# The last SwiGLU's up projection: 20 of its 22 tiles as seven quarter products, with weight sums made by accumulating DMAs

## The chip, the cores and the metric

The kernel runs on one core of one Trainium2 chip. The metric is the device time of one execution in microseconds (us). The engines are named PE (TensorE), DVE (VectorE), ACT (ScalarE), POOL (GpSimd) and SP (SyncE, which here only issues DMAs).

## The reference

The reference runs two transformer blocks over 512 tokens of 1024 channels in float32. The first mixes with a Fourier transform and a gated bidirectional scan and has a convolutional feed-forward part. The second has two layers: a retention mixer and a SwiGLU, then a short convolution mixer and a SwiGLU. Only the last SwiGLU is changed. With h the normalised and modulated activations (512 x 1024), it computes

```
hidden = silu(h @ w1) * (h @ w3)      # w1, w3: 1024 x 2816
x      = x + gate * (hidden @ w2)     # w2: 2816 x 1024
```

and a final RMS norm follows.

## The kernel before

**Split products.** Every large product is done in float32r with each operand split in two: `hi` (rounded to float32r) and `lo` (the rest). `three` (L446) issues three matmuls for one 128 x 128 weight tile: hi x hi, hi x lo, lo x hi, all at L451. Activations lie with channels on the partitions, so that one tile of a weight is the stationary operand and 512 tokens are the moving one.

**The weight stream.** All weights are 350 blocks of 512 KB (128 x 1024), in order of use. SP loads block n into `w_raw[n % 2]` (L907) once the low part of block n - 2 is made. ACT copies it to `w_hi` (L402, `split_hi`), DVE subtracts for `w_lo` (L410, `split_lo`); these are rings of four, and both work three blocks ahead: `split_hi` for block b makes block b + 3 and waits until PE is done with block b - 1. DVE counts `lo_ready`, PE counts `block_done`.

**Engine programs.** Each engine has its own instruction list, written out by hand in order or looped with a register (`Fori`), and semaphores join them. An engine that waits holds everything behind it in its list.

**The stage around the change.** A hidden tile (128 of the 2816 hidden channels) takes two blocks, one of w1 and one of w3, each 8 k tiles x 3 matmuls of 512 columns into one bank (`bx`, `by`). ACT applies silu to the first bank into `sw`, DVE multiplies by the second (L2047), ACT makes `hid_hi` (L1555), DVE `hid_lo` (L2051). The first two tiles are different: `first_tiles_pe` runs their four blocks in halves of 256 tokens, since the norm before (`transition_act`, `transition_dve`) delivers the halves of `hx_hi` and `hx_lo` one after the other. The other 20 tiles run in a loop of two tiles (`swiglu_pe`, `swiglu_act`, `swiglu_dve`). `hidden_down_pe` follows with 8 output tiles of 22 x 3 matmuls each, the last of them in halves (`ending_pe`).

**Retention and POOL.** POOL does some work for the first block's feed-forward part (low parts of weights, the gate product, `hid_lo`) and is then without work until the end. The retention mixer takes the time from about 830 to 1345 us; 128 further loads of 512 KB for the modulation (`ada_raw`, two buffers, issued by ACT) go beside the weights, up to the first SwiGLU.

Of the kernel before, what the change touches and what calls it, by code (L numbers as in the profile page):

```python
# [60 lines left out]
B_SD1 = B_SW1 + 2 * HT  # L61
N_BLOCKS = B_SD1 + HT

# [76 lines left out]
def program(nc, wstream, ada_kn, ada_nk, x_in, ctx1_in, ctx2_in, cols_in, crow_in, ident_in, masks_in,  # L140
            dft1_in, dft2_in, rope_in, dec_in, out):
    with ExitStack() as ctx:
# [25 lines left out]
        ada_raw = [sb(f"ada_raw{s}", [P, D]) for s in range(2)]  # L168
        r_crow = region(12 * KB)
# [20 lines left out]
        dft1 = sb("dft1", [P, 2 * P])  # L190
# [72 lines left out]

        r_a = r_arena
# [56 lines left out]
        dft1_landed, dft2_landed, masks_landed = sem("dft1_landed"), sem("dft2_landed"), sem("masks_landed")  # L321
# [24 lines left out]
        ctx2_landed, rope_landed, dec_landed = sem("ctx2_landed"), sem("rope_landed"), sem("dec_landed")  # L346
# [15 lines left out]
        act_scaled, dve_scaled = sem("act_scaled"), sem("dve_scaled")  # L362

# [29 lines left out]

        def split_hi(act, b):

            nb = b.plus(AHEAD)
            if nb.at >= N_BLOCKS:
                return
            act.wait_ge(raw_ready[nb.at % RAW], nb.loads())
            if nb.at >= RING:  # L400
                act.wait_ge(block_done, nb.count(1 - RING))
            nc.scalar.activation(w_hi[nb.at % RING][:], w_raw[nb.at % RAW][:], ACT.Copy).then_inc(hi_ready, 1)  # L402

        def split_lo(dve, b):
# [5 lines left out]
            nc.vector.tensor_tensor(w_lo[nb.at % RING][:], w_raw[nb.at % RAW][:],  # L410
# [157 lines left out]

        def transition_act(act, nm, job, shift, first_block, eps=eps_col, scale=None, extra=None, fourth=True):
# [10 lines left out]
            def hi(j, h):  # L580
                act.wait_ge(nm.scaled, nm.tiles + KT * h + j + 1)
                nc.scalar.activation(hx_hi[:, j, HALF[h]], tnorm[j % 2][:, HALF[h]], ACT.Identity, bias=shift(j))\  # L582
# [48 lines left out]
        def transition_dve(dve, nm, done, gate, gain, shift, first_block, late=lambda j: None, fourth=True):  # L631
# [6 lines left out]
            def scaled(j, h):  # L638
                if j >= 2:
                    dve.wait_ge(nm.lo, nm.tiles + KT * h + j - 1)  # L640
                nc.vector.scalar_tensor_tensor(out=tnorm[j % 2][:, HALF[h]], in0=res[:, j, HALF[h]], scalar=gain(j),  # L641
                                               in1=nm.rstd[:, HALF[h]], op0=ALU.mult, op1=ALU.mult).then_inc(nm.scaled, 1)

            def lo(j, h):
                dve.wait_ge(nm.scaled, nm.tiles + KT * h + j + 1)
                dve.wait_ge(nm.hi, nm.tiles + KT * h + j + 1)
                nc.vector.scalar_tensor_tensor(out=hx_lo[:, j, HALF[h]], in0=tnorm[j % 2][:, HALF[h]], scalar=shift(j),  # L647
# [136 lines left out]

        JX = {"gates": 0, "q": 8, "merge": 20, "up": 36, "ret": 80, "sw0": 80 + 10 * HEADS - 2}
        JX["cin"] = JX["sw0"] + HT
        JX["sw1"] = JX["cin"] + 16
        JX["end"] = JX["sw1"] + HT
# [6 lines left out]
        JY["sd1"] = JY["sw1"] + HT  # L795
# [62 lines left out]

        block = ctx.enter_context(nc.Block())
# [3 lines left out]
        def _(sp):  # L863
# [35 lines left out]
            sp.dma_start(dft1[:], dft1_in).then_inc(dft1_landed, 16)  # L899
            sp.dma_start(masks[:], masks_in).then_inc(masks_landed, 16)  # L900
            for row in (ROW_C2, ROW_CTX2):
                crow_load(row, crow_landed)
            with sp.Fori(1, N_BLOCKS // RAW - 1) as i:
                for s in range(RAW):
# [3 lines left out]
                        .then_inc(raw_ready[s], 16)  # L908
            def store(t, cut):
                sp.dma_start(out[t * P:(t + 1) * P, cut], out_tok[:, t, cut]).then_inc(out_stored, 16)  # L910
# [139 lines left out]
        def swiglu_pe(pe, first_block, jx, jy, nm):  # L1050
# [6 lines left out]
            with pe.Fori(0, HT // 2 - 1) as i:  # L1057
                for u in (2, 3):
                    for kind in range(2):
                        block_pe(pe, *job(i, u, kind))  # L1060
# [41 lines left out]
        def _(pe):  # L1102
# [210 lines left out]
            pe.wait_ge(dft1_landed, 16)  # L1313
# [209 lines left out]
            swiglu_pe(pe, B_SW1, JX["sw1"], JY["sw1"], nffn1)  # L1523
# [8 lines left out]
            hidden_down_pe(pe, B_SD1, JY["sd1"], sw_l[1], 0, None, none, lambda ct: out_turn_pe(ct - 1) if ct else None)  # L1532


        def swiglu_act(act, w, first_block, jx, jy, ada0_at):

            def two_tiles(i):
                for u in range(2):
                    b = Block(first_block + 2 * u, i, 4)
                    if u or not isinstance(i, int):  # L1540
# [5 lines left out]
                    opening = isinstance(i, int) and u == 0  # L1546
# [1306 lines left out]
```

## Time and profile before

| | us |
|---|---|
| median of 3 runs | 2272.06 |
| lowest, highest | 2271.41, 2272.27 |
| profiled execution: span, first to last instruction | 2270.2 |
| PE busy in it | 2252.1 |
| DVE, ACT, POOL busy | 1407.1, 828.0, 167.8 |
| bytes moved by DMA | 273.94 MB, mean 121 GB/s |

The profiled execution's own time is recorded as its span; the timed runs are other executions and have some 1.9 us more around it. Busy shares of PE are of modelled ends of pipelined matmuls, so the pace of products is read from the distance of starts. Times inside the execution are from the span's start.

### The profile page before, as it was taken

To read this page: it belongs to the slowest core of one execution; us is meant where nothing else is said; L and a number is where in the kernel's file an instruction comes from. 1 tells how busy PE (TensorE), PEld (TensorE's weight loads), DVE (VectorE), ACT (ScalarE), POOL (GpSimd) and SP (SyncE) were. 2 spreads that over 40 slices of the span, in tenths; PEclk is the share of its full clock that TensorE was granted. 3 is DMA by queue.
4 is the path that set the end of the run, shared out by engine and by line. 5 is a ranking of instruction groups with operands and counts; after the bars stand their busy time and mean duration, and the time that the engine had idled before them with its cause. 6 is when DMAs were issued, how large, how long until landed. Compare 5 with 4: busy or idle time off the path is not lost.

```text
span 2270.2 us, 30637 instructions
## 1 busy us (share of the span) xinstructions
PE 2252.1 (99%) x10984; PEld 1885.9 (83%) x10984; DVE 1407.1 (62%) x2155; ACT 828.0 (36%) x1175; POOL 167.8 (7%) x97
## 2 busy tenths in 40 slices
PE   9999999999999999999999999999999999999998
PEld 4888888888888898888888878888888889888887
DVE  5558766689999876755647477565436446333322
ACT  4534442355553343323233243222224224232222
POOL 0000000046764000000000000000000000000000
PEclk9999999999999999999999999999999999999999
DMA  8432115423234625232423226555432322322322
GB/s 314 158 130 75 63 62 179 149 75 102 92 108 147 218 67 164 76 121 75 134 96 108 96 78 211 192 191 194 133 102 75 106 98 75 111 92 95 99 93 75
DMA packets 74073, 273.94 MB, mean 121 GB/s; under 512 B 8192, under 2 KB 9088, under 8 KB 72832
## 3 DMA queue, kind: packets, MB, share of 16 engines
q1 hardware_dynamic: 54544, 199.74, 26.7%
q10 hardware_dynamic: 19440, 72.96, 9.7%
q8 instruction: 62, 1.02, 0.2%
q14 instruction: 27, 0.22, 0.0%
HBM read 270.57 MB, written 2.10 MB: 120 GB/s over the span
## 4 chain that ended last, share of the span: by engine, by line
PE 94%; DVE 3%; issue 1%; ACT 1%; DMA 1%; SPq 0%; DVEq 0%
PE bank L451 90%; PE bank L1250 1%; DMA res<-in_x 1%; DVE rstd L635 1%; DVE hx_lo L647 1%; PE bank L1332 0%; PE bank L1108 0%; DVE tnorm L641 0%; PE bank L1305 0%; ACT hx_hi L582 0%; DVE w_lo L410 0%; PE bank L1274 0%; DVE std L476 0%; DVE rt L2470 0%; PE bank L1247 0%
## 5 line engine op out<-in xcount | busy, mean ns | idle before, releaser
L451 PE MATMUL bank<-hx_hi,w_hi 128*128 128x512 f32 (+1 forms) x1936 | 733.5, 379 | 5.7 <-DVE hx_lo L647 4.9
L451 PE MATMUL bank<-hx_hi,w_lo 128*128 128x512 f32 (+1 forms) x1936 | 723.0, 373 | 0.0
L451 PE MATMUL bank<-hx_lo,w_hi 128*128 128x512 f32 (+1 forms) x1936 | 723.0, 373 | 0.0
L410 DVE TENSOR_TENSOR w_lo<-w_raw,w_hi 128x1024 fp32r<-128x1024 f32 x305 | 373.2, 1224 | 415.9 <-ACT w_hi L402 409.4
L402 ACT ACTIVATE w_hi<-w_raw 128x1024 fp32r<-128x1024 f32 x350 | 369.1, 1055 | 392.1 <-PE bank L451 338.4
L451 PEld LDWEIGHTS bank<-hx_hi,w_hi 128*128 128x128 f32 x1936 | 364.7, 188 | 73.6 <-issue 4.9
L451 PEld LDWEIGHTS bank<-hx_hi,w_lo 128*128 128x128 f32 x1936 | 364.4, 188 | 64.8
L451 PEld LDWEIGHTS bank<-hx_lo,w_hi 128*128 128x128 f32 x1936 | 364.7, 188 | 63.5 <-issue 1.4
L2399 DVE SCALAR_TENSOR_TENSOR bank<-zpad,cols,bank 128x512 f32<-128x512 f32 x352 | 232.1, 746 | 4.7 <-ACT bank L1827 4.6
L451 PE MATMUL bank<-hid_hi,w_hi 128*128 128x512 f32 (+1 forms) x594 | 218.5, 368 | 0.0
L451 PE MATMUL bank<-hid_hi,w_lo 128*128 128x512 f32 (+1 forms) x594 | 217.2, 366 | 0.0
L451 PE MATMUL bank<-hid_lo,w_hi 128*128 128x512 f32 (+1 forms) x594 | 217.1, 365 | 0.0
L432 DVE CUSTOM_DVE_ANT_0 ada_raw<-ada_raw,crow 128x1024 f32<-128x1024 f32 x128 | 157.1, 1227 | 0.2
L451 PEld LDWEIGHTS bank<-hid_hi,w_lo 128*128 128x128 f32 x594 | 112.0, 189 | 18.1
L451 PEld LDWEIGHTS bank<-hid_lo,w_hi 128*128 128x128 f32 x594 | 112.1, 189 | 18.0
L451 PEld LDWEIGHTS bank<-hid_hi,w_hi 128*128 128x128 f32 x594 | 112.0, 189 | 17.9
L2691 POOL TENSOR_TENSOR w_lo<-w_raw,w_hi 128x1024 fp32r<-128x1024 f32 x44 | 105.2, 2408 | 5.6 <-ACT w_hi L402 5.6
L1555 ACT ACTIVATE hid_hi<-sw 128x512 f32 (+1 forms) x44 | 27.8, 632 | 194.8 <-DVE sw L2047 194.8
L2047 DVE TENSOR_TENSOR sw<-sw,bank 128x512 f32<-128x512 f32 x44 | 30.2, 687 | 71.8 <-PE bank L451 71.8
L1549 ACT ACTIVATE sw<-bank 128x512 f32<-128x512 f32 x44 | 26.3, 597 | 110.2 <-PE bank L451 110.2
L451 PE MATMUL bank<-w_hi,hx_hi 128*128 128x512 f32 x160 | 62.3, 390 | 0.0
L451 PE MATMUL bank<-w_lo,hx_hi 128*128 128x512 f32 x160 | 62.3, 389 | 0.0
(327 smaller groups left out, 2780.3 us busy)
## 6 DMA issues: line engine op xcount, KB each, us to landing
w_raw<-in_wstream SPq DMA_DIRECT2D x350, 512.0 KB, 3.7
ada_raw<-in_ada_nk ACTq DMA_DIRECT2D x128, 512.0 KB, 3.9
ada_w<-in_ada_kn SPq DMA_DIRECT2D x5, 1024.0 KB, 18.0
dec<-in_dec ACTq DMA_DIRECT2D x4, 960.0 KB, 4.7
ada_w<-in_ada_kn SPq DMA_DIRECT2D x6, 512.0 KB, 7.1
res<-in_x SPq DMA_DIRECT2D x2, 1024.0 KB, 14.1
out_x<-out_tok SPq DMA_DIRECT2D x4, 448.0 KB, 3.0
crow<-in_crow SPq DMA_DIRECT2D x3, 512.0 KB, 8.2
```

The costliest lines, as they stand in the source:

```text
L402: nc.scalar.activation(w_hi[nb.at % RING][:], w_raw[nb.at % RAW][:], ACT.Copy).then_inc(hi_ready, 1)
L410: nc.vector.tensor_tensor(w_lo[nb.at % RING][:], w_raw[nb.at % RAW][:], w_hi[nb.at % RING][:].bitcast(F32), ALU.subtract).then_inc(lo_read ...
L432: nc.vector.tensor_tensor_reduce(w[:], w[:], crow[:, row, :], 1.0, 0.0, ALU.mult, ALU.add, ada_sum[:, a % 4:a % 4 + 1]).then_inc(ada_done, 1)
L451: ins = nc.tensor.matmul(out_ap, s, m, start=first and at == 0, stop=last and at == n - 1)
L635: nc.vector.reciprocal(nm.rstd[:, HALF[h]], nm.std[:, HALF[h]]).then_inc(nm.rec, 1)
L647: nc.vector.scalar_tensor_tensor(out=hx_lo[:, j, HALF[h]], in0=tnorm[j % 2][:, HALF[h]], scalar=shift(j), in1=hx_hi[:, j, HALF[h]].bitcast ...
L1250: ins = nc.tensor.matmul(dst, level_k[c % 2][:, h * P:(h + 1) * P], pair_halves(hq, c, r - 1, h), start=True, stop=True)
L1549: nc.scalar.activation(sw[u][:], bx[(jx + u) % 2][:], ACT.Silu).then_inc(x_free, 1)
L1555: nc.scalar.activation(hid_hi[:, bass.ds(i * 2 + u, 1), :].rearrange("p o n -> p (o n)"), sw[u][:], ACT.Copy).then_inc(sw_h[w], 1)
L2047: nc.vector.tensor_tensor(sw[u][:], sw[u][:], by[(jy + u) % 2][:], ALU.mult).then_inc(y_free, 1)
L2399: nc.vector.scalar_tensor_tensor(out=grid, in0=zpad[s][k][:, t // 3:t // 3 + ROWS, t % 3:t % 3 + GRID], scalar=cols[:, bass.ds(cw, 1)], in ...
L2691: nc.gpsimd.tensor_tensor(w_lo[nb.at % RING][:], w_raw[nb.at % RAW][:], w_hi[nb.at % RING][:].bitcast(F32), ALU.subtract).then_inc(lo_read ...
```

## The change

Two whole tiles (`TILEWISE`) are left as they were. Each of the other 20 is a "quad": the pair of weight tiles is seen as a 2 x 2 matrix (rows w1 and w3, columns even and odd k tiles), the activations as one of 2 x 2 (even and odd k tiles, first and second half of the tokens). The four quarter results come from seven quarter products (Winograd's form of Strassen's method), each of 4 k tiles x 3 matmuls of 256 columns.

Four products take sums of weights (`LOWER` = w21 + w22, `FIRST` = w11 + w21, `CROSS` = w11 + `LOWER`, `ALL` = w12 + `CROSS`), which POOL makes in HBM: per batch of up to 3 quads a copy from HBM to HBM and four accumulating DMAs, each step behind a wait. Four products take combinations of activations, which DVE and ACT make once, behind the two whole tiles (`sums_dve`, `combined_hi`, `combined_lo`). The norm ahead of the stage now keeps all its tiles in `t_norm` for that. The 20 x 2 blocks become 20 x 3.5, each of two quarter forms. From the first quad on, blocks go through four raw buffers (`w_raw` and the two of the modulation), with SP's loads written out singly. Results are joined from three banks per quad by one ACT copy and five DVE operations. Some DMA semaphores are merged to free others.

```diff
+TILEWISE = 2
+N_QUADS = HT - TILEWISE
+B_QUAD = B_SW1 + 2 * TILEWISE
+B_SD1 = B_QUAD + 7 * N_QUADS // 2
+PRODUCTS = [(W11, W22, CROSS, LOWER, FIRST, ALL, W12), (W11, CROSS, LOWER, FIRST, ALL, W22, W12)]
+SUM_BATCH = 3
+        quad_raw = w_raw + ada_raw
...
+        COMBINED = [0, 1, 3, 2]
...
+            sp.wait_ge(ada_done, 128)
+            sp.wait_ge(summed, SUMS_DONE)
+            for n in range(B_QUAD, N_BLOCKS):
+                slot, landed, _ = raw_at(Block(n))
+                sp.wait_ge(lo_ready, n - (RAW if n < B_QUAD + RAW else 2 * RAW) + 1)
...
+                sp.dma_start(slot[:], src).then_inc(landed, 16)
...
+        def sums_dve(dve):
...
+            nc.vector.tensor_tensor(t_shift[:], even, odd, ALU.subtract).then_inc(t_shifted, 1)
+            for n, (out_, a, b) in enumerate(((t1, x12, x11), (t2, x22, t1), (t3, x12, x22), (t4, x21, t2))):
+                if n in (1, 3):
+                    dve.wait_ge(t_sum, OPENED + n)
+                nc.vector.tensor_tensor(out_, a, b, ALU.subtract).then_inc(t_sum, 1)
+                yield
...
+        def quad_pe(pe, g):
...
+            of = {W11: (x11, bank_a, 0), CROSS: (t2, bank_a, 1), LOWER: (t1, bank_b, 0), FIRST: (t3, bank_b, 1),
+                  ALL: (x22, bank_c, 0), W22: (t4, bank_c, 1), W12: (x21, bank_a, 0)}
+            for n, form in enumerate(PRODUCTS[g % 2]):
...
+                if not second:
+                    pe.wait_ge(lo_ready, B_QUAD + b + 1)
+                if g == 0 and form in (CROSS, LOWER, FIRST, W22):
+                    pe.wait_ge(t_lo_ready, OPENED + {W22: 3, CROSS: 2, LOWER: 1, FIRST: 4}[form])
...
+                if form == W12:
+                    pe.wait_ge(q_mid, OPENED + g + 1)
+                for j in range(KT // 2):
+                    cut = slice(second * FORM + j * P, second * FORM + (j + 1) * P)
+                    xh, xl = x(j)
+                    for m, (w, mx) in enumerate(((w_hi[slot], xh), (w_hi[slot], xl), (w_lo[slot], xh))):
+                        ins = nc.tensor.matmul(dst[:, HALF[half]], w[:, cut], mx, start=opens and j == 0 and m == 0,
+                                               stop=j == KT // 2 - 1 and m == 2, skip_group_check=True)
...
+            swiglu_act(act, 1, B_SW1, JX["sw1"], JY["sw1"], None, TILEWISE, combinations_act)
+            if TILEWISE == 2:
+                combinations_act(1)
+            for g in range(N_QUADS):
+                at = list(windows(g))
+                split_hi(act, Block(B_QUAD + at[0]))
+                if g == 0:
+                    combined_hi(act, COMBINED[-1])
+                else:
+                    quad_silu_act(act, g - 1)
+                split_hi(act, Block(B_QUAD + at[1]))
+                if g >= 1:
+                    quad_hidden_hi(act, g - 1)
+                quad_first_act(act, g)
+                for b in at[2:]:
+                    split_hi(act, Block(B_QUAD + b))
...
+            def combinations_dve(n):
+                if n == 1:
+                    made_sums = sums_dve(dve)
+                    next(made_sums)
+                    next(made_sums)
+                    combined_lo(dve, COMBINED[0], 1)
+                    next(made_sums)
+                    next(made_sums)
+                    combined_lo(dve, COMBINED[1], 2)
+                    combined_lo(dve, COMBINED[2], 3)
+            swiglu_dve(dve, 1, B_SW1, JY["sw1"], None, TILEWISE, combinations_dve)
+            if TILEWISE == 2:
+                combinations_dve(1)
+            for g in range(N_QUADS):
+                at = list(windows(g))
+                split_lo(dve, Block(B_QUAD + at[0]))
+                if g == 0:
+                    combined_lo(dve, COMBINED[-1], 4)
+                else:
+                    quad_hidden_dve(dve, g - 1)
+                split_lo(dve, Block(B_QUAD + at[1]))
+                if g >= 1:
+                    quad_hidden_lo(dve, g - 1)
+                quad_mid_dve(dve, g)
+                split_lo(dve, Block(B_QUAD + at[2]))
+                quad_inner_dve(dve, g)
+                for b in at[3:]:
+                    split_lo(dve, Block(B_QUAD + b))
+                quad_outer_dve(dve, g)
...
+            done = 0
+            for at in range(0, N_QUADS, SUM_BATCH):
...
+                nc.gpsimd.dma_start(quad_sums[q].rearrange("q h p n -> p q h n"),
+                                    quad_first[q].rearrange("q h p n -> p q h n")).then_inc(summed, 16)
+                pool.wait_ge(summed, 16 * (done + 1))
+                nc.gpsimd.dma_start(lower, w22, accum_op=ALU.add).then_inc(summed, 16)
+                nc.gpsimd.dma_start(first, w21, accum_op=ALU.add).then_inc(summed, 16)
+                pool.wait_ge(summed, 16 * (done + 3))
+                nc.gpsimd.dma_start(cross, lower, accum_op=ALU.add).then_inc(summed, 16)
+                pool.wait_ge(summed, 16 * (done + 4))
+                nc.gpsimd.dma_start(every, cross, accum_op=ALU.add).then_inc(summed, 16)
+                done += 5
+                pool.wait_ge(summed, 16 * done)
```

`windows(g)` gives the blocks that end while quad g runs: four for even g, three for odd. `combined_lo` makes one low part: one DVE operation of 1024 elements for combinations 0 and 3, four of 256 for 1 and 2, whose modulation shift is a column of its own; `combined_hi` likewise on ACT. `quad_mid_dve` subtracts ACT's copy of one half of a bank from the other half.

## Rows read from the trace of the kernel before

**Rows 1.** The page: busy time of the engines; the chain by line.
```profile
PE 2252.1 (99%) x10984; PEld 1885.9 (83%) x10984; DVE 1407.1 (62%) x2155; ACT 828.0 (36%) x1175; POOL 167.8 (7%) x97
...
PE bank L451 90%; PE bank L1250 1%; DMA res<-in_x 1%; DVE rstd L635 1%; DVE hx_lo L647 1%; PE bank L1332 0%; PE bank L1108 0%; DVE tnorm L641 0%; PE bank L1305 0%; ACT hx_hi L582 0%; DVE w_lo L410 0%; PE bank L1274 0%; DVE std L476 0%; DVE rt L2470 0%; PE bank L1247 0%
```
**Rows 2.** The chain in order of time: start us, us, what.
```profile
1901.44 258.78 PE bank L451 x1215
2160.66 15.02 PE bank L451 x66
```
**Rows 3.** Timeline of PE at both ends: start us, us, engine, line, operation.
```profile
1919.87 0.28 PE L451 MATMUL bank<-hx_hi,w_lo 128*128 128x256 f32 x1
1919.99 0.40 PE L451 MATMUL bank<-hx_hi,w_hi 128*128 128x512 f32 x1
...
2137.62 0.39 PE L451 MATMUL bank<-hid_hi,w_hi 128*128 128x512 f32 x1
```
**Rows 4.** Timeline of PE, one product of the half-width opening.
```profile
1903.07 0.28 PE L451 MATMUL bank<-hx_hi,w_hi 128*128 128x256 f32 x1
```
**Rows 5.** Timelines of ACT and DVE behind the two opening tiles.
```profile
1922.80 1.06 ACT L402 ACTIVATE w_hi<-w_raw 128x1024 fp32r<-128x1024 f32 x1 [1.02 <-DMA w_raw<-in_wstream]
1925.75 0.63 ACT L1555 ACTIVATE hid_hi<-sw 128x512 fp32r<-128x512 f32 x1 [1.89 <-DVE sw L2047]
...
1923.89 1.23 DVE L410 TENSOR_TENSOR w_lo<-w_raw,w_hi 128x1024 fp32r<-128x1024 f32 x1 [1.34 <-ACT w_hi L402]
1925.04 0.68 DVE L2047 TENSOR_TENSOR sw<-sw,bank 128x512 f32<-128x512 f32 x1
1926.49 0.69 DVE L2051 TENSOR_TENSOR hid_lo<-sw,hid_hi 128x512 fp32r<-128x512 f32 x1 [0.77 <-ACT hid_hi L1555]
```
**Rows 6.** Durations: the page's group of weight copies, timelines of 256-column operations.
```profile
L402 ACT ACTIVATE w_hi<-w_raw 128x1024 fp32r<-128x1024 f32 x350 | 369.1, 1055 | 392.1 <-PE bank L451 338.4
...
1893.15 0.88 DVE L641 SCALAR_TENSOR_TENSOR tnorm<-res,mod_a,rstd 128x256 f32<-128x256 f32 x2
...
1893.67 0.91 ACT L582 ACTIVATE hx_hi<-tnorm,ada 128x256 fp32r<-128x256 f32 x2 [0.26 <-DVE tnorm L641]
```
**Rows 7.** Windows at the end (PEclk: granted clock); timeline and chain, small products.
```profile
2264.00:2265.00 1.00, 0.66 (x6) 0.42 (x5) 0.25 (x2) 0.35 (x2) 0.00 (x0) 1.00 0.00 0
...
2267.00:2268.00 1.00, 0.00 (x0) 0.00 (x0) 0.00 (x0) 0.00 (x0) 0.00 (x0) 1.00 0.99 401
2268.00:2269.00 1.00, 0.00 (x0) 0.00 (x0) 0.00 (x0) 0.00 (x0) 0.00 (x0) 0.54 0.96 345
...
1.06 3.79 PE L1122 MATMUL bank<-ones 128*128 128x128 f32 x16 [1.06 <-DVE eps_col L2163]
...
239.52 0.89 PE bank L1250 x8
```
**Rows 8.** Windows (PE first; last DMA share, GB/s); waits 718 to 1100; L907 landings.
```profile
10.00:15.00 5.00, 5.00 (x13) 0.86 (x12) 0.00 (x0) 0.00 (x0) 0.00 (x0) 1.00 1.01 428
...
718.00:830.00 112.00, 111.85 (x570) 95.32 (x570) 87.26 (x159) 39.88 (x59) 0.00 (x0) 1.00 0.55 175
1357.00:1590.00 233.00, 233.00 (x1103) 196.16 (x1102) 147.84 (x236) 74.06 (x100) 0.00 (x0) 1.00 0.59 194
...
ACT w_hi L402 <- DMA w_raw<-in_wstream: 31.7, 13, 5.4
...
DMA to landing us min/median/max: 3.3/3.7/6.8
```
**Rows 9.** Timeline: a block's next product on PE, ACT's first reader.
```profile
1936.34 0.39 PE L451 MATMUL bank<-hx_hi,w_hi 128*128 128x512 f32 x1
...
1936.62 0.60 ACT L1549 ACTIVATE sw<-bank 128x512 f32<-128x512 f32 x1 [2.85 <-PE bank L451]
```
**Rows 10.** Timeline of POOL, its last instruction; the page's DMA issues.
```profile
716.36 1.44 POOL L2704 TENSOR_TENSOR hid_lo<-hidden,hid_hi 128x512 fp32r<-128x512 f32 x1 [0.81 <-ACT hid_hi L1837]
...
dec<-in_dec ACTq DMA_DIRECT2D x4, 960.0 KB, 4.7
```

More of the change, by code:

```diff
@@ L60 @@
 B_SW1 = B_COUT + 8
-B_SD1 = B_SW1 + 2 * HT
+TILEWISE = 2
+N_QUADS = HT - TILEWISE
+B_QUAD = B_SW1 + 2 * TILEWISE
+B_SD1 = B_QUAD + 7 * N_QUADS // 2
 N_BLOCKS = B_SD1 + HT
+FORM = KT // 2 * P
+HALVES = [0, 2, 4, 6, 1, 3, 5, 7]
+W11, W12, W22, LOWER, CROSS, FIRST, ALL = range(7)
+PRODUCTS = [(W11, W22, CROSS, LOWER, FIRST, ALL, W12), (W11, CROSS, LOWER, FIRST, ALL, W22, W12)]
+OPENED = 16
+SUM_BATCH = 3
 COLS = {}
@@ L857, in down_bank, with place, made, windows @@
             return bx[ct] if first_block == B_DOWN and ct < 2 else by[(job0 + ct) % 2]
+        q_banks = [[bw[0], bx[0], by[0]], [bw[1], bx[1], by[1]]]
+        def place(g, n):
+            return divmod(7 * g + n, 2)
+        def made(engine, g, form):
+            b, second = place(g, PRODUCTS[g % 2].index(form))
+            if second:
+                engine.wait_ge(block_done, B_QUAD + b + 1)
+            else:
+                engine.wait_ge(q_form, OPENED + b + 1)
+        def windows(g):
+            return range((7 * g + 1) // 2, (7 * g + 8) // 2)
@@ L1056, in swiglu_pe @@
                                     (*job(None, 1, 0), True)], fourth=lambda: (*job(None, 1, 1), True))
[L1057 to L1060, printed above, removed]
+            if tiles > 2:
+                with pe.Fori(0, tiles // 2 - 1) as i:
+                    for u in (2, 3):
+                        for kind in range(2):
+                            block_pe(pe, *job(i, u, kind))
         def square_pe(pe, first_block, jy, m_hi_, m_lo_, ready, nm):
@@ L1545, in two_tiles @@
                     act.wait_ge(lo_ready, b.count(AHEAD - 1))
-                    opening = isinstance(i, int) and u == 0
+                    opening = isinstance(i, int) and i == 0 and u == 0
                     if opening:
@@ L1559, in swiglu_act @@
             two_tiles(0)
-            with act.Fori(1, HT // 2) as i:
-                two_tiles(i)
+            if beside is not None:
+                for n in range(1, tiles // 2):
+                    beside(n)
+                    two_tiles(n)
+            else:
+                with act.Fori(1, tiles // 2) as i:
+                    two_tiles(i)
         def square_act(act, first_block, job0, nm, beside=none):
@@ L2055, in swiglu_dve @@
             two_tiles(0)
-            with dve.Fori(1, HT // 2) as i:
-                two_tiles(i)
+            if beside is not None:
+                for n in range(1, tiles // 2):
+                    beside(n)
+                    two_tiles(n)
+            else:
+                with dve.Fori(1, tiles // 2) as i:
+                    two_tiles(i)
         def ending_dve(dve, first, gate):
```

244 lines of the change are left out of this document (204 added, 40 removed).

## The prediction

> **What bounds the kernel now.** I read the page's busy times and its chain first: PE is busy 99% of the span, and 90% of the chain is the one line that issues the split products [rows 1]. So PE's time counts, and what the other engines do counts only where PE waits for it. The chain in order of time then shows the stage of the change as one unbroken PE piece of 258.78 us from 1901.44 on, which runs on into the last down projection [rows 2]. The timeline gives the seam: the opening of the stage in half-width products ends, and full-width ones begin, at 1919.99; the first product on the hidden tiles starts at 2137.62 [rows 3]. Between them lie 40 blocks of 24 products, 217.63 us, 0.2267 us for one of 512 columns. Half-width ones start every 0.120 us: from 1903.07 to 1919.87 there are 140 steps in 16.80 us [rows 3, 4].
>
> **Part 1: 20 tiles as quarter products (a gain).** A tile now is 48 products of 512 columns, 48 x 0.2267 = 10.88 us. Afterwards it is seven quarter products of 4 k tiles x 3 terms, 84 of 256 columns, 84 x 0.120 = 10.08 us. I take the pace of [rows 4], since those products have the same halves of the same banks and a weight load each. So one eighth fewer columns gives only 0.80 us or 7.4% a tile, as both widths carry the same part beside their columns, 2 x 0.120 - 0.2267 = 13.3 ns: 20 x 0.80 = 16.0 us.
>
> The Trainium skill's page "TensorE: Matmul & The Clock Gate" (section "Wait — 56ns, not 53.3ns?") puts back-to-back products at the columns over 2.4 GHz and about 2.5 ns more. As an estimate from it, 256 columns take 109.2 ns, a tile 9.17 us, and the 20 tiles save 34.1 us in place of 16.0. The rows show 120.0 for this width (and 226.7 where the page has 215.8), so the trace doesn't agree, and I go by the rows.
>
> **Part 2: the sums of activations (a loss).** The four combinations are built only after the two whole tiles, on DVE and ACT, in order. In the first quad (even), W22 is the second product, and it waits for three finished combinations (0, 1 and 3). PE reaches that wait 12 x 0.120 = 1.44 us after 1919.99, at 1921.43. When is it served? By the rows of DVE and ACT [rows 5]: the last weight split before the second tile's gate product (1923.89 now) waited for an ACT copy that itself waited 1.02 us for its weights; with four raw buffers those have landed, so the split begins at about 1922.8, the gate product at 1923.9, the hidden copy on ACT ends at 1925.3 and hid_lo at 1926.1. Then come four subtractions of 1024 elements and the low parts. The nearest row for 1024 elements is the weight split, 1.23 us, 1.15 from start to start where the next is ready (1923.89 to 1925.04). Low parts 0 and 3 are one such instruction, low part 1 four of 256 columns at 0.40 from start to start (two take 0.88, one 0.48), 1.6 [rows 6]. So t_shift 0.1, t1 1.15, t2 1.2, low 0 1.15, t3 1.15, t4 1.2, low 1 1.65, low 3 1.15: 8.75 us, to 1934.9. ACT's high parts (one copy of 1.05, four of 0.42 [rows 6]) lie beside this; the last waits for t4 and ends 0.6 us before it is wanted. PE thus stands from 1921.4 to 1934.9, 13.5 us. The bounds are 13.0 (no hand-over gap at all from 1922.8 on) and 15.8 (seven steps at their full 1.23 with the 0.11 of a hand-over, as from 1926.38 to 1926.49, and the wait of 1.02 left).
> After that, combination 2 is ready at about 1937.7; FIRST wants it 4.3 us after W22 began, at 1939.2, so it doesn't stop PE. From W22 on there are 139 products of 1.44 us, 200.2 us: the last ends at 2135.1, against 2137.6 now. **Net of parts 1 and 2: -2.5 us.**
>
> **Part 3: PE's clock after the hole.** No row of before shows a hole like this. At the end of the kernel PE's work stops in 2264 to 2265, and the granted clock is 1.00 up to 2268, 0.54 in the next us and 0.50 then [rows 7]: the lower of the two levels, 1.2 of 2.4 GHz, within 4 us of idling. I expect it in the hole. What it takes to rise again, the start shows best: the first 16 small products take 3.79 us (0.237 each), the same shape later 8 in 0.89 (0.111 each) [rows 7]. So some 3.8 us of work at half speed, of which half is lost: 1.8 us. Bounds: 0 (no fall) and 3.6 (twice as long as at the start).
>
> **Part 4: inside the quads.** *Weights:* 512 KB for each 2.88 us of PE is 182 GB/s; from 1357 to 1590 us the kernel already moves 194 GB/s and PE is busy 233.00 of 233.00 us [rows 8]. With four buffers a load has 11.5 us for a round in place of 10.9 in two. ACT needs per quad 3.5 weight copies of 1.05, three halves of 0.42 and one hidden copy of 0.63, 5.6 us; DVE 3.5 splits of 1.23, inner, hidden and low part at 0.69 and four halves of 0.42, 8.1 us of 10.08. Both fit in total. The tight place is W12, which waits for q_mid, since it accumulates on the bank half that q_mid still reads. In odd quads the chain starts at the end of LOWER: 0.28 until ACT starts (PE's block ends at 1936.34, ACT starts at 1936.62 [rows 9]), weight copy 1.05, split on DVE 1.15, hidden low part 0.65, q_mid 0.42, hand-overs 0.2: 3.75 us, against three products, 4.32. 0.57 us to spare, so no cost; the cover gone, each 0.1 us beyond it costs 10 x 0.1 us, as there are ten odd quads. Even quads have 1.4 us more. *Unrolled code:* the opening half-width products are unrolled too and keep 0.120, so I cost it at nothing (upper bound 0.4%, 0.8 us, from the unrolled down projection's 15.02 us for 66 [rows 2] against 66 x 0.2267).
>
> **Part 5: sums of weights.** POOL's last work now ends at 717.8 [rows 10]; from there it issues 35 DMAs, 7 rounds of a copy and four accumulations, each round in four waited steps: 20 MB copied and 20 MB added. It has nothing behind it. SP waits for the last before it loads the first quad's block, at about 1890: 1170 us for 35, 33 us each, against 4.7 us for a 960 KB load now [rows 10]. I take it as done in time. What it can cost is the shared DMA engines. Now they are busy 0.55 of the time from 718 to 830, and PE is busy 111.85 of these 112.00 us, though from 718 to 1100 ACT waited 31.7 us in 13 times for weights [rows 8]. A weight load lands in 3.7 us (at most 6.8) [rows 8]; a slot's round of landing, copy 1.05, split 1.23 and 0.6 for issue and semaphores must fit two blocks, 10.9 us, so PE stands still only if landings pass 8.0 us for long. Transferring 512 KB at the 428 GB/s of the start [rows 8] takes 1.2 us of the 3.7, so a load that shares each engine half and half lands at about 5. I take 0; lower bound 0, as added traffic can't help; the upper is the second rival.
> The Trainium skill's page "DMA: Bandwidth & Descriptors" (section "Issuing engines are not separate DMA queues") says the same against the change: POOL's transfers interleave with the weight stream on the same 16 engines. No row here shows a POOL transfer.
>
> **Part 6: the rest.** The first down projection product follows the last W12 at once: bank 0 was freed by quad 18, and the last hidden tile (ready some 4 us after W12) is wanted 63 products, 14.3 us, later. The merged semaphores join transfers that have long landed. The wider normalised tile only changes an address.
>
> **Sum.** -16.0 + 13.5 + 1.8 = -0.7 us on the profiled execution, whose span is 2270.2; the runs' median, 2272.06, lies 1.9 above it, and I take that margin as unchanged: **2271.4 us**. Its own range, from the bounds of parts 2 and 3 and of the unrolled code: 2269 to 2276.
>
> **Rivals.**
> *Quads paced by DVE (slower).* If the chain of part 4 takes 4.9 us instead of 3.75 (half-size operations from PSUM with waits on DVE's own results could cost that), PE stands 0.6 us in each odd quad: +6, 2277.4; it decides from a chain of 4.32 on. For it: every wait is in order on two engines. Against: half-size rows of 0.42 with hand-overs inside 0.1. Chance 0.12.
> *Weight stream starved in retention (slower).* From landings of 8.0 us on; at 10 us a pair of blocks takes 12.9 in place of 10.9, +1.0 a block. 40 MB at half of 428 GB/s take 190 us, 35 blocks: +35, 2306; at 8.3 us it is +5. For it: ACT already waits for weights in this stretch, and accumulations read twice. Against: PE is three blocks ahead, and 194 GB/s from two queues cost nothing. Chance 0.16.
> *A pace nearer to the columns (faster).* If the quads' products lost the 13.3 ns, they were 20 x 84 x 0.0133 = 22.3 us faster: 2249. It would have to be a pace that no row has [rows 4]. Chance 0.02. (The Trainium skill's page "TensorE: Matmul & The Clock Gate", section "Wait — 56ns, not 53.3ns?", goes this way; by it the gain would be an estimated 18.1.) *Less of a hole:* a hole 4 us shorter, were the sums to run before the second tile's gate product; the code's order speaks against it: 2267.4. Chance 0.07.
> *It doesn't do what it says:* the products per tile could stay PE-equal if 84 weight loads paced it; the weight loads are busy all the time in the half-width stretch, but at 0.120 that is in the price. Chance 0.03; at 0.125 a product it is 20 x 84 x 0.005 = +8.4, 2279.8.
>
> **How the numbers follow.** The forecast has 0.60. 0.2% is 4.5 us, about what a measurement of this kernel can tell from no change: 2267.5 to 2276.6. The forecast's 0.60 lies in it but for 0.02 on each side; of the paced quads and of starvation's mild end a quarter, 0.07, falls inside too. Faster 0.02 + 0.02 + 0.07 = 0.11; slower 0.02 + 0.21 + 0.03 = 0.26; same 0.63. Range for 8 in 10: 2266 to 2284; left out are most of starvation and the page's pace.
>
> **What would show it.** PE idle for 13 to 15.8 us from about 1921.4, released by DVE's low part of a combination; a granted clock of 0.5 in the hole and shortly behind; 256-column products every 0.120 us; first hidden product near 2137; no PE wait for q_mid; weight landings under 8 us from 718 on and all sums done long before 1890. Wrong are the steps if the hole is under 10 us, if quads take over 10.3 us each, or if the stages between 718 and 1345 have moved.

## The result and the profile after

| kernel | median us (lowest to highest, runs) | ratio to before |
|---|---|---|
| before | 2271.73 (2271.23 to 2272.27, 4) | |
| after | 2281.44 (2280.16 to 2282.12, 4) | 1.0041 [1.0029, 1.0053] |

The change costs 9.7 us; the forecast was a gain of 0.7. The profiled execution of after has a span of 2279.6 us, 9.4 over before's.

The page of after, busy times and the chain by engine:

```profile
PE 2243.4 (98%) x11704; PEld 1912.3 (84%) x11704; DVE 1491.5 (65%) x2300; ACT 872.3 (38%) x1255; POOL 207.9 (9%) x132
...
PE 88%; DVE 5%; DMA 3%; issue 2%; ACT 1%; SPq 0%; POOL 0%; DVEq 0%; ACTq 0%
```

PE is busy 8.7 us less than before [rows 1], in a span that is 9.4 longer: it waits, and DMAs now stand in the chain. I read the chain of waits in order of time next and compare where its long PE pieces start. Before (start us, us, what; the start of retention and of the first SwiGLU behind it):

```profile
829.86 106.35 PE bank L451 x564
...
1357.32 242.69 PE bank L451 x1144
```

After, the same two places, then the quads and the first product on the hidden tiles:

```profile
839.21 106.36 PE bank L495 x564
...
1366.71 233.39 PE bank L495 x1103
...
1944.20 202.55 PE bank L1016 x1668
2146.75 22.47 PE bank L495 x99
```

Retention starts 9.35 us later (839.21 for 829.86), the first SwiGLU 9.39, the first hidden product (2146.59 on PE's timeline, for 2137.62 [rows 3]) 8.97. So the stage of the change gains 0.4 us, retention loses nothing, and the loss lies ahead of 839 us. At 717 us POOL begins the sums; their first and last instruction (start us, us, engine, line, operation):

```profile
717.18 1.00 POOL L3040 DMA_DIRECT2D quad_sums<-in_quad_first  x1
...
1091.89 1.14 POOL L3048 DMA_DIRECT2D quad_sums<-quad_sums  x1 [4.70 <-DMA quad_sums<-quad_sums]
```

**The first block's down projection, 718 to 830 us.** The windows of after (PE first; then the granted clock, the DMA engines' mean busy share, GB/s), for the stage, two short stretches in it, and retention while the sums ran:

```profile
718.00:830.00 112.00, 106.32 (x504) 89.45 (x503) 79.75 (x142) 33.77 (x46) 9.66 (x9) 0.95 0.91 272
792.00:796.00 4.00, 4.00 (x12) 3.12 (x11) 3.96 (x9) 0.00 (x0) 0.00 (x0) 0.58 1.02 370
824.00:828.00 4.00, 3.62 (x12) 2.72 (x13) 1.58 (x3) 0.98 (x2) 1.22 (x1) 0.50 0.72 177
840.00:1230.00 390.00, 389.47 (x1868) 327.21 (x1867) 248.07 (x357) 124.96 (x178) 28.50 (x25) 1.00 0.64 182
```

Where before had a DMA share of 0.55 and PE busy 111.85 us [rows 8], it is 0.91 and 106.32. The DMA issues of that stretch (KB each, median us to landing) and the weight loads' landings:

```profile
w_raw<-in_wstream SPq DMA_DIRECT2D x19, 512.0 KB, 8.1
ada_raw<-in_ada_nk ACTq DMA_DIRECT2D x14, 512.0 KB, 7.6
quad_sums<-in_quad_first POOLq DMA_DIRECT2D x2, 3072.0 KB, 16.8
quad_sums<-in_quad_more POOLq DMA_DIRECT2D x4, 768.0 KB, 11.4
quad_sums<-quad_sums POOLq DMA_DIRECT2D x3, 768.0 KB, 10.7
...
DMA to landing us min/median/max: 3.5/8.1/9.6
```

Three streams share the DMA engines here: weights, modulation rows, sums. A weight load lands in 8.1 us, for 4.0 in the same stretch before (3.7 [rows 8] is the whole run's median); a modulation load in 7.6 for 4.3. Who waits (us in total, times, longest; 700 to 840 us), before and then after:

```profile
ACT w_hi L402 <- PE bank L451: 28.7, 10, 4.9
ACT w_hi L402 <- DMA w_raw<-in_wstream: 25.5, 7, 5.4
```

```profile
ACT w_hi L446 <- DMA w_raw<-in_wstream: 61.5, 14, 9.6
...
DVE crow L473 <- DMA ada_raw<-in_ada_nk: 8.8, 4, 3.8
...
ACT w_hi L446 <- PE bank L495: 7.0, 4, 3.8
```

Before, ACT's copies waited about as long for PE to free a ring slot (28.7 us: then the lead of three blocks is full) as for landings (25.5 us). After, they wait almost only for landings. DVE waits for modulation rows too, 8.8 us for 2.2 before, and its splits stand behind that in its list. The copies and splits themselves last as long as before (1.06 and 1.22 us); they only start later. PE, however, never waits for a weight in this run. It stops where it wants the sums of two norms, whose squares and partial sums stand in ACT's and DVE's lists behind late copies and splits. ACT and then PE at the two places:

```profile
785.19 1.06 ACT L446 ACTIVATE w_hi<-w_raw 128x1024 fp32r<-128x1024 f32 x1 [8.39 <-DMA w_raw<-in_wstream]
788.49 2.53 ACT L511 ACTIVATE c_sq<-ctx_t 128x256 f32<-128x256 f32 x5 [0.18 <-DVE c_std L520]
...
817.89 1.06 ACT L446 ACTIVATE w_hi<-w_raw 128x1024 fp32r<-128x1024 f32 x1 [8.28 <-DMA w_raw<-in_wstream]
```

```profile
791.16 0.70 PE L526 MATMUL bank<-c_std,ones 128*128 128x256 f32 x2 [1.85 <-DVE c_std L520]
...
791.94 0.98 PE L495 MATMUL bank<-hid_hi,w_hi 128*128 128x512 f32 x1
...
795.55 0.39 PE L495 MATMUL bank<-hid_hi,w_lo 128*128 128x512 f32 x1
...
823.86 1.22 PE L540 MATMUL bank<-std,ones 128*128 128x256 f32 x2 [3.44 <-DVE std L520]
825.46 1.22 PE L542 MATMUL bank<-sq,ones 128*128 128x256 f32 x2 [0.38 <-ACT sq L619]
```

The copy at 785.19 waited 8.39 us for its weights; the squares follow it, and the norm's sum begins at 791.16 (before at 789.68). At the second place the copy at 817.89 is late, and split, residual update and partial sum follow it in DVE's list. The stops are 1.85 + 3.44 + 0.38 = 5.7 us. Behind each the granted clock is at the lower of its two levels (0.58 and 0.50 in the windows): eight steps from 791.94 to 795.55 take 3.61 us for 8 x 0.2267 = 1.81, and from the second norm's sum to retention's start it is 15.35 us (823.86 to 839.21) for 12.79 before (817.07 to 829.86), 2.2 more without the 0.38. Together 5.7 + 1.8 + 2.2 = 9.7 us; after had been 0.5 us ahead at 718 (the long piece of products that runs into this stage starts at 467.57 for 468.11), so 9.9 are to be explained.

**The stage of the change.** PE at the hole, and the windows there:

```profile
1944.20 0.58 PE L1016 MATMUL bank<-t_hi,w_hi 128*128 128x256 f32 x1 [13.23 <-DVE t_lo L971]
...
1948.85 0.39 PE L1016 MATMUL bank<-t_hi,w_hi 128*128 128x256 f32 x1
```

```profile
1936.00:1938.00 2.00, 0.00 (x0) 0.00 (x0) 1.97 (x3) 1.14 (x2) 0.00 (x0) 0.50 0.37 147
1949.00:1950.00 1.00, 1.00 (x10) 1.00 (x9) 0.62 (x2) 0.38 (x1) 0.00 (x0) 0.96 0.06 16
1953.00:2146.00 193.00, 193.00 (x1611) 193.00 (x1610) 143.46 (x201) 97.03 (x143) 0.00 (x0) 1.00 0.56 183
```

A hole of 13.23 us; the clock at the lower level in it and over the first 4.65 us of products behind it (at 0.213 for 0.120); then the quads run with PE busy 193.00 of 193.00 us.

### The profile page after: what moved, and what is told of

Its sections match the earlier page's. It is cut to its first block, busy times and chain, and to the rows that moved or that the text cites. A ratio compares the mean times of both kernels' runs of the same rounds, so it can differ in the third digit from the quotient of the medians.

```text
span 2279.6 us, 31967 instructions
## 1 busy us (share of the span) xinstructions
PE 2243.4 (98%) x11704; PEld 1912.3 (84%) x11704; DVE 1491.5 (65%) x2300; ACT 872.3 (38%) x1255; POOL 207.9 (9%) x132
## 4 chain that ended last, share of the span: by engine, by line
PE 88%; DVE 5%; DMA 3%; issue 2%; ACT 1%; SPq 0%; POOL 0%; DVEq 0%; ACTq 0%
PE bank L495 75%; PE bank L1016 9%; DMA w_raw<-in_wstream 2%; PE bank L1491 1%; DVE w_lo L454 1%; DMA ada_raw<-in_ada_nk 1%; DMA res<-in_x 1%; DVE hx_lo L694 0%; ACT w_hi L446 0%; PE bank L1573 0%; DVE rstd L682 0%; PE bank L1349 0%; PE bank L1546 0%; DVE std L520 0%; DVE crow L473 0%
## 5 line engine op out<-in xcount | busy, mean ns | idle before, releaser
L495 PE MATMUL bank<-hx_hi,w_hi 128*128 128x512 f32 (+1 forms) x1616 | 608.8, 377 | 5.6 <-DVE hx_lo L694 4.9
L495 PE MATMUL bank<-hx_lo,w_hi 128*128 128x512 f32 (+1 forms) x1616 | 598.5, 370 | 0.0
L495 PE MATMUL bank<-hx_hi,w_lo 128*128 128x512 f32 (+1 forms) x1616 | 598.5, 370 | 0.0
L495 PEld LDWEIGHTS bank<-hx_hi,w_hi 128*128 128x128 f32 x1616 | 304.6, 188 | 60.5 <-issue 4.9
L495 PEld LDWEIGHTS bank<-hx_hi,w_lo 128*128 128x128 f32 x1616 | 304.3, 188 | 52.3
L495 PEld LDWEIGHTS bank<-hx_lo,w_hi 128*128 128x128 f32 x1616 | 304.6, 189 | 51.4 <-issue 1.4
L1016 PE MATMUL bank<-hx_hi,w_hi 128*128 128x256 f32 x320 | 90.6, 283 | 0.0
L1016 PE MATMUL bank<-hx_lo,w_hi 128*128 128x256 f32 x320 | 90.6, 283 | 0.0
L1016 PE MATMUL bank<-hx_hi,w_lo 128*128 128x256 f32 x320 | 90.6, 283 | 0.0
L1016 PE MATMUL bank<-t_hi,w_hi 128*128 128x256 f32 x240 | 69.1, 288 | 13.2 <-DVE t_lo L971 13.2
## 6 DMA issues: line engine op xcount, KB each, us to landing
quad_sums<-in_quad_first POOLq DMA_DIRECT2D x6, 3072.0 KB, 16.4
```

The source lines that it names most:

```text
L495: ins = nc.tensor.matmul(out_ap, s, m, start=first and at == 0, stop=last and at == n - 1)
L1016: ins = nc.tensor.matmul(dst[:, HALF[half]], w[:, cut], mx, start=opens and j == 0 and m == 0, stop=j == KT // 2 - 1 and m == 2, skip_grou ...
```

## The experiments

All times are medians; each group was timed beside its own runs of the kernel before, whose median is given. My theory: the sums' traffic beside two load streams in the first down projection makes the weights late there, and that is the whole loss. Rivals: the loss belongs to retention, or to the quads, or the sums cost the same wherever they run.

**1. Sums later** (before: 2271.85).

```
+            pool.wait_ge(lo_ready, B_RET + 6)     # from 857 us, in retention
             done = 0
             for at in range(0, N_QUADS, SUM_BATCH):
```

> The sums of weights begin only when PE is in retention (POOL waits for the low part of the sixth retention block, about 850 us). Theory (the stretch decides: beside the down projection's two load streams the sums push weight landings past 8 us, ACT stands behind its weight copies, PE stops twice and its clock falls): the 9.9 us between 718 and 840 vanish and retention stays free, 2272 us (+-1.5), weight landings in that stretch back at a median of 4. Rival (sums cost PE about as much wherever they run): the loss moves into retention, 2278 to 2282. Rival (another part of the change slows this stretch, such as the merged waits): it stays where it is, 2281.

2272.84 (2272.08 to 2276.28, 10 runs), ratio 1.0004 [0.9994, 1.0014], as expected. The stage 718 to 830 is as before again (PE 111.83 of 112 us). But the profiled run, this kernel's slowest, loses 3.3 us between 840 and 1230; the window, and PE's waits 840 to 1360:

```profile
840.00:1230.00 390.00, 386.13 (x1809) 322.59 (x1809) 241.50 (x343) 122.25 (x172) 40.19 (x35) 1.00 0.78 214
...
PE bank L495 <- DVE res L2721: 4.7, 4, 2.5
```

(before 389.47 and 1.4 us). They lie where one head of retention ends and the next begins. So retention is not immune, only less exposed.

**2. No sums** (quads load unsummed weights): the loop on POOL and SP's wait for it go.

> POOL issues no sums; the quads load the unsummed forms in place of the sums, so the sums are left out of the computation. The price of the sums and nothing else goes. Theory: 2272 us (+-1.5), the same as with late sums within 1 us, since late sums are hidden whole. Rival (late sums still cost something in retention): this one is faster than the late one by 2 us or more. Rival (the sums are not the cause): 2281.

2271.97 (2271.42 to 2272.83, 10 runs), ratio 1.0 [0.999, 1.0009]. The loss is gone with the sums. With hole and slow clock still there, the stage of the change alone is worth nothing that this can tell from the 0.7 us of the forecast.

**3. and 4. Four whole tiles ahead of the quads**, sums early (3) and late as in 1 (4).

```
-TILEWISE = 2
+TILEWISE = 4
```

> Four whole tiles before the quads instead of two, 18 quads; sums as early as in the change. Theory of the hole (13.4 us, then 2.1 us of half clock, because the combinations of activations are built while PE has nothing else): the combinations lie beside the second pair of whole tiles, the hole is under 2 us, the clock stays at 1.00, the stage gets 18 x 0.80 = 14.4 us shorter than whole tiles, and the early price of the sums stays: 2281.4 - 15.5 + 1.6 = 2267.5 us (2266 to 2270). Rival (the hole is one of data landing or of DVE's and ACT's work as such, and moves with the quads): a hole of 8 to 13 us stays, 2278 to 2283.

> Both: four whole tiles and sums from retention on. If the two losses are independent terms, both go: 2271.7 - 14.4 + up to 1.5 for the seam = 2257.5 to 2259 us, faster than the kernel before by 0.55 to 0.63%. Rival (the terms share a cause, or late sums cost in retention): 2262 or more.

(3): 2271.04 (2266.55 to 2274.07, 10 runs), ratio 0.9996 [0.9986, 1.0005]; (4): 2262.94 (2261.9 to 2263.89, 4 runs), 0.9958 [0.9941, 0.9975]. In both the hole is gone. (3) comes out above its range of 2266 to 2270: it still pays in the down projection (landings of 7.6 us, PE 107.36 of 112), and a little in retention (388.46 of 390). (4) misses its expectation by some 4 us and comes out as its rival says (2262 or more): its window 840 to 1230 has PE at 386.05 us, the head seams of 1 again.

**5. The kernel before with the sums alone** (before: 2271.78), the loop on POOL as in after, read by nobody (its semaphore is freed by merging that of one other load).

> The kernel before, to which only the 35 DMAs of sums are added on POOL, of the same sizes and from the same place (717 us); nobody reads them, and the last SwiGLU has its old products. Theory (the sums' traffic beside the weight loads and the loads for the modulation rows in the first down projection costs the time): about 2271.8 + 9.7 = 2281.5 us, landings of weights in 718:830 at 8 us median for 3.4, PE busy there 106 of 112 us, and nothing lost later. Rival (the loss comes of the quarter products or of the stage of the change, and the two costs only meet in the changed kernel): within 2 us of 2271.8, PE busy 111.8 of 112 in 718:830.

2285.27 (2284.25 to 2289.92, 4 runs), ratio 1.0066 [1.005, 1.0083]: +13.5 us, more than after loses, with no quads at all. PE's waits 718 to 840 us:

```profile
PE bank L451 <- DVE res L2133: 2.7, 1, 2.7
PE bank L496 <- DVE std L476: 2.1, 1, 2.1
PE bank L498 <- ACT sq L572: 0.9, 1, 0.9
```

The rival that needs the quads is out: the sums alone are enough. The longest of these stops, up to 762.61, lies at no norm. The chain in order of time ahead of it (start us, us, what):

```profile
750.40 8.84 DMA ada_raw<-in_ada_nk
759.25 1.23 DVE crow L429
...
761.90 0.66 DVE res L2133
```

Here a modulation load is late. DVE's work on its rows comes late with it, and the residual update behind that in DVE's list is what PE waits for. So the third stream does not only take its share of the DMA engines; its own lateness can stop PE too. Another 1.2 us goes in retention (PE 388.24 of 390 in 840 to 1230), where nothing was expected. That the whole is 13.5 and not 9.7 shows that the price hangs on how the streams fall together.

**6. Sums apart, four whole tiles** (same group): one batch at each head of retention, away from its end, the last two from the second down projection on.

```
             for at in range(0, N_QUADS, SUM_BATCH):
+                h = at // SUM_BATCH
+                pool.wait_ge(lo_ready, B_RET + 16 * h + 6 if h < HEADS else B_SD0 + 4)
```

> Four whole up tiles ahead of the 18 quarter-product tiles, and the sums issued in six batches apart: batch 0 to 3 each at the sixth block of its head in retention (three tiles in some 57 us of the 80 that are left before the head's seam), batches 4 and 5 from the second down projection on (1590 us). Theory (sums cost only where a norm or the rotations at a head's seam must get their weights at once; there the late sums cost 3.4 us): the 2262.9 us of four whole tiles with late sums, less 3.4, so 2259.5 us (2258 to 2261), the waits of PE on the residual (DVE res) at the seams back to 1.4 us from 4.8. Rival (the sums cost the same wherever they run beside retention): 2262.9 us again.

2259.9 (2259.59 to 2260.49, 4 runs), ratio 0.9947 [0.9931, 0.9964], as expected: the best version, 21.5 us faster than after. PE's window 840 to 1230, its wait at the head ends, and the chain in the last stage:

```profile
840.00:1230.00 390.00, 389.46 (x1831) 325.59 (x1830) 245.35 (x348) 123.99 (x174) 17.52 (x15) 1.00 0.54 156
...
PE bank L495 <- DVE res L2721: 1.4, 4, 0.6
...
1950.45 175.90 PE bank L1016 x1464
2126.36 22.47 PE bank L495 x99
```

**7. PE kept at work in the hole, no sums** (same group).

```
+                if g == 0 and form == W22:
+                    for _ in range(100):
+                        nc.tensor.matmul(bank[4][:, HALF[0]], w_hi[B_QUAD % RING][:, :P], hx_hi[:, 0, HALF[0]],
+                                         start=True, stop=True, skip_group_check=True)
```

> No sums are issued (the quads load unsummed weights, so their products are not the reference's), and ahead of the first combined product PE does 100 idle products of 256 columns into a free bank while it waits for the activation combinations. Theory (the clock fell because PE stood still 13.2 us, and that costs 2.1 us by 23 products at 0.213 for 0.120): the granted clock stays at 1.00 behind the hole, products at 0.120 from the start, 2271.97 - 2.1 = 2269.9 us. Rival (the half pace behind the hole has another cause, as operands that arrive late): 2271.97 us, and 23 products at 0.213 as before.

2269.59 (2268.81 to 2271.21, 10 runs), ratio 0.9991 [0.9981, 1.0], against 2271.97 in 2. The timeline behind the hole:

```profile
1936.17 0.39 PE L1020 MATMUL bank<-t_hi,w_hi 128*128 128x256 f32 x1 [1.26 <-DVE t_lo L971]
1936.39 0.28 PE L1020 MATMUL bank<-t_lo,w_hi 128*128 128x256 f32 x1
```

As expected, products step by 0.12 us at once, and the chain's piece of 1668 products is 200.42 us for 202.70 in 2: 2.3 us. The half pace came of PE's standing still.

**8. The modulation loads at an eighth of their bytes** (same group; as many loads, sums as in after).

```
-            act.dma_start(ada_raw[a % 2][:], src)
+            act.dma_start(ada_raw[a % 2][:, :cols], src[:, :cols])     # cols = 128 in the first down projection
```

> The changed kernel, in which the 16 loads of modulation weights in the first down projection bring an eighth of their columns (64 KB for 512 KB; the rows worked out from them are not the reference's); the sums run there as in the changed kernel. Theory (three streams share the DMA engines in that stage, none alone asks for too much): landings of the weights 4 to 5.5 us for 8.1, PE's two stops of 1.85 and 3.44 us gone, 718:830 PE busy 111 of 112, and 2272 to 2274 us for 2281.4. Rival (the sums' own packets, 3 MB at once, hold the engines however few other loads there are): landings of 7 us or more, 2279 to 2282 us.

2272.35 (2271.92 to 2275.08, 10 runs), ratio 1.0003 [0.9994, 1.0013]. The window 718 to 830 and the landings:

```profile
718.00:830.00 112.00, 111.84 (x572) 95.43 (x571) 87.53 (x159) 40.05 (x58) 11.80 (x11) 1.00 0.86 233
...
DMA to landing us min/median/max: 3.5/6.2/9.7
```

The time is as expected. The landings were expected at 4 to 5.5 us and are 6.2, at a DMA share of 0.86, yet PE doesn't stop. Weights and sums slow each other here without a price; it takes the third stream at its full size. The cut takes out that stream's share of the DMA engines and most of its own lateness (DVE waits 3.3 us for its rows, for 8.8), so the two are not told apart.

**9. and 10. Where in the down projection** (before: 2272.23). (9): two tiles' sums at 717 us, over before the norms; (10): three tiles' sums begun only at its end; the rest of both as in 6.

```
-            for at in range(0, N_QUADS, SUM_BATCH):
+            for n, at in enumerate([0, 2, 5, 8, 11, 14, 17]):          # 9
+                if n:
+                    pool.wait_ge(lo_ready, B_RET + 16 * n - 10 if n <= HEADS else B_SD0 + 4)
...
+                pool.wait_ge(lo_ready, B_DOWN + 21 if n == 0 else ...)   # 10
```

> The changed kernel with its sums moved apart: two tiles' sums at once at 717 us, in flight for some 50 us beside the first down projection and done before the norms at its end begin (789 us), then six batches of three, one at the sixth block of each of the four heads of retention and two from 1599 us on. Theory (PE pays only where a short chain over ACT and DVE is wanted at once, as the norm's sums at 789 and 817 us, not for the sums' traffic as such): landings of 7 to 8 us in 718:765 with no stop of PE, the row of retention's chain at 829 to 830 us, 2270.5 to 2272.5 us. Rival (each us of sums beside the down projection costs its share of the 9.9 us, 48 of 112): +4.2, so 2276 us.

> The changed kernel with its sums moved apart: the first three tiles' sums begin at the 21st block of the first down projection (791 us, behind the first of the two norms' sums), so that they are in flight from there to some 850 us; the rest one batch at each head of retention and two from 1599 us on. Theory (the second norm's sum at 817 us is what pays): PE stops there once, about 3.8 us with the wait on ACT's square, and 2.6 us more at half clock behind it: 2271.7 + 6.4 = 2278 us. Rival (each us of sums beside the down projection costs its share of the 9.9 us, 39 of 112): +3.4, 2275 us, without one long stop.

(9): 2272.14 (2270.77 to 2273.07, 10 runs), ratio 1.0001 [0.9991, 1.0011]; (10): 2271.48 (2270.53 to 2272.97, 10 runs), 0.9996 [0.9987, 1.0006]. Their windows 718 to 830, (9) and then (10):

```profile
718.00:830.00 112.00, 111.84 (x572) 95.37 (x571) 87.71 (x159) 39.90 (x58) 4.90 (x5) 1.00 0.68 213
```

```profile
718.00:830.00 112.00, 111.84 (x570) 95.30 (x569) 87.14 (x159) 39.77 (x58) 3.49 (x3) 1.00 0.67 215
```

(9) came as the theory says: 48 us of three streams, landings of 6.5 us in 718 to 765 (7 to 8 were expected), nothing lost. Its transfers here are smaller too (two tiles'); experiment 11 has that size without a pause, and it does lose. (10) came out against both: its first copy was issued at 801.36, ten us later than meant, it and the sums behind it ran across the second norm's sum, and it cost nothing. So the norm's place alone isn't the price. By 801 the modulation loads of this stage had all been issued (the last at 785.8), and the low parts ahead of the norms came as early as without sums (the table behind experiment 12). My reading is that PE pays only when the lead has been eaten before such a place.

**11. and 12. Smaller batches, from 717 us without a pause** (before: 2272.38): `SUM_BATCH` of 2 and of 1 for 3.

> The changed kernel, its sums from 717 us on without a pause, but in ten batches of two tiles (copies of 2 MB, sums of 512 KB) in place of seven of three. Theory (PE pays once the landings pass some 8 us and the lead of three blocks is used up; the size of POOL's transfers sets the landings, 6.5 us with two tiles and 8.4 with three): landings in 718:790 at 6 to 7 us, no stop of PE at the norms' sums, retention from 829 to 830.5 us, 2271.5 to 2274 us (head seams in retention may lose up to 3). Rival (it is the length of the overlap, 112 us without a pause, whatever the size): stops as in the changed kernel and 2279 to 2282 us.

> The changed kernel, its sums from 717 us on without a pause in twenty batches of one tile (copies of 1 MB, sums of 256 KB). Theory (the size of POOL's transfers sets the landings): landings in 718:790 at 5.5 us or less, no stop of PE in the first down projection nor at the head seams, 2270.5 to 2272.5 us; the sums end later than with three, about 1150 to 1250 us, which nobody waits for. Rival (overlap, whatever the size): stops at the norms' sums and 2277 us or more.

| tiles a batch | landings 718 to 830, us (median) | PE of 112 us | time over before, us | ratio |
|---|---|---|---|---|
| 3 (after) | 8.1 | 106.32 | 9.7 | 1.0041 [1.0029, 1.0053] |
| 2 | 6.5 | 107.02 | 4.8 (2277.17; 2274.3 to 2283.58, 10 runs) | 1.0022 [1.0013, 1.0032] |
| 1 | 5.6 | 111.35 | 0.4 (2272.75; 2271.45 to 2274.91, 10 runs) | 1.0002 [0.9993, 1.0012] |

The order is the theory's, but two tiles were expected at no loss for landings of 6 to 7 us and lose 4.8; the profiled execution is the slowest of its ten, with one stop of 4.6 us at the second norm's sum. One tile came out just above its range (2270.5 to 2272.5), with landings of 6.3 us in 718 to 790 for the 5.5 expected. Size is not all that changed: POOL's queue moved 11.5, 11.0 and 8.1 MB in this stretch.

So a median landing of 8 us is no sharp edge: (3) and (5) lose at 7.6 and 7.3 us, and two tiles at 6.5. What sorts the runs better is how late DVE makes the last low part ahead of the first norm's squares. Its line in 2 (no sums) and in after:

```profile
771.92 1.23 DVE L454 TENSOR_TENSOR w_lo<-w_raw,w_hi 128x1024 fp32r<-128x1024 f32 x1 [0.88 <-ACT w_hi L446]
```

```profile
778.63 1.22 DVE L454 TENSOR_TENSOR w_lo<-w_raw,w_hi 128x1024 fp32r<-128x1024 f32 x1
```

| run | that low part, us later than in 2 | PE of 112 us, 718 to 830 |
|---|---|---|
| 10 | 0.2 | 111.84 |
| 9 | 3.5 | 111.84 |
| 8 | 3.6 | 111.84 |
| 12 (one tile) | 5.5 | 111.35 |
| after | 6.7 | 106.32 |
| 11 (two tiles) | 6.8 | 107.02 |
| 3 | 9.0 | 107.36 |
| 5 | 12.3 | 106.23 |

Up to some 5 us the lead covers it; from 6.7 on PE loses 5 us or so. This is one profiled execution of each and was read after the fact, not forecast. Which loads make the lateness, and why one kernel's runs differ by 9 us, stays open.

## Why the prediction was wrong

*The step that failed* is part 5: "a load that shares each engine half and half lands at about 5. I take 0". It came at a median of 8.1 us in 718 to 830, and the term that was put at 0 measured 9.9 us. I had worked from two sharers, and there are three: 14 modulation loads go beside the weights in that stage, and a copy of 3 MB is not done in between but lasts 16.8 us. By the prediction's own bound (a round of 8.1 + 1.05 + 1.23 + 0.6 = 11.0 us for two blocks of 10.9) this is just past what the stage can bear, for 112 us on end. The bound is too loose all the same: experiments 5 and 11 lose at medians of 7.3 and 6.5 us. It counts neither the loads above the median nor DVE's waits for modulation rows; which of these matters is not shown. The Trainium skill's page "DMA: Bandwidth & Descriptors" (section "Issuing engines are not separate DMA queues") says that DMAs issued by different engines run on the same 16 DMA engines and interleave; the prediction quoted it against the change. The trace agrees: the engines' share went from 0.55 to 0.91, weight loads from 4.0 to 8.1 us and modulation loads from 4.3 to 7.6. I gave the sharing a rival and no term of the sum. Two of the signs named beforehand came: landings above 8 us, and a retention stage that begins 9.35 us later.

*The second rival* had the mechanism, landings from 8.0 us on, but put it in retention and priced it at 35 us. Retention asks for less: 16 blocks a head, and a head is 129.67 us (its norm's sum comes at 936.21 and again at 1065.88 before), so two blocks have 16.2 us and not 10.9. There PE was busy 389.47 of 390 us, as before, with the sums beside it. The loss came in the 112 us ahead of it. I had read that stage's window, and took its 111.85 busy us as room; its room was the three blocks of lead. The waits that I had read held the warning: of ACT's 31.7 us for weights in 718 to 1100, 25.5 lie in 718 to 830.

*How it is paid* was foreseen nowhere: not as a wait for weights but as two stops at norms behind late copies and splits, 5.7 us, and the slow clock behind each, 4.0 us. Two fifths of the price are the clock's. That the result lies inside the range all the same (2266 to 2284) is owed to the second rival's mild end, not to the sum.

*Part 1* is right: 0.120 us a product; 193.00 us of PE in 193.00. *Part 2:* the hole is 13.23 us for 13.5, released by DVE's low part as said. *Part 3:* some 22 products at 0.213 for 0.120 lose 2.1 us for 1.8; experiment 7 gives 2.3 back. That the size fits is in part luck: while the 16 small products of the start, from which it was taken, ran at 0.237, the granted clock read 1.00 (1 to 5 us), so that row shows no rise of the clock. *Part 4:* no PE wait for q_mid, and no loss in the quads. *Part 6* holds. Together the stage gains 0.4 us for 0.7; experiment 2, without the sums, is at ratio 1.0, so that a gain this small is not shown.

*The other rivals:* the quads are not paced by DVE; no pace nearer to the columns appears; the hole was not shorter.

## What to carry to other kernels

Price a transfer in the background by what it makes of the landings of the loads beside it, and hold that against the time which each stage leaves for a round of its buffers: stage by stage, with every stream that is already there, not over the time until the result is wanted. Where the copier waits for PE, the lead is full and is the room there is. Waits for landings eat it, and they cost nothing until it is spent: in experiments 8 and 12 ACT waited 54.3 and 55.0 us for landings in 700 to 840, and PE lost next to nothing there. Once it is spent, the first short chain behind the copier, in its own list or in the next engine's, pays, rather than the product that wants the weight. Small transfers, or the same ones spaced out in a stage with longer rounds, were free here or nearly so, and then most of the gain that the arithmetic promised could be had (2259.9 us: 11.9 of the 14.4 us for 18 quads).

## What the runs showed of the hardware

- In after, beside the other loads, an accumulating DMA of 768 KB within the chip's memory landed in 10.0 us (median of 12), a copy of 3 MB in 16.4; their issue took POOL 0.9 to 1.3 us each.
- The same 40 MB from POOL in smaller transfers let the weight loads land sooner: 8.1, 6.5 and 5.6 us in 718 to 830 for copies of 3, 2 and 1 MB (7.3 and 7.6 in two other runs with 3 MB), while the last sum was issued at 1092, 1126 and 1234 us. From 3 to 2 MB POOL's traffic in that stretch hardly fell (11.5 to 11.0 MB); at 1 MB it was 8.1 MB, so that size and pace are not told apart there.
- After PE had stood still for 1.85 us, the granted clock read 0.58 from 792 to 796 us; after 100 idle products of 256 columns and a stop of 1.26 us it read 1.00. The length of a stop alone does not tell: in the kernel before, PE stood still for 2.67 us up to 1350.80, and the granted clock read 1.00 through it and in the ten us behind it.
